# A diffusion step on one core: the latent Hyena transforms split by token parity, expert weights in 4 MB transfers, fewer residual blocks carried into PSUM at the end

### What is the reference?

```python
def fft_long_conv(z, kernel):
    L = z.shape[1]
    zf = jnp.fft.rfft(z.astype(jnp.float32), n=2 * L, axis=1)
    kf = jnp.fft.rfft(kernel, n=2 * L, axis=0)
    return jnp.fft.irfft(zf * kf[None], n=2 * L, axis=1)[:, :L].astype(z.dtype)
...
def expert_choice_ffn(h, p):
    B, L, D = h.shape
    tok = h.reshape(B * L, D)
    cap = EC_CAPACITY * (B * L) // N_EXPERTS
    aff = jax.nn.softmax((tok @ p['w_router']).astype(jnp.float32), axis=-1)
    gate, idx = lax.top_k(aff.T, cap)
    xe = tok[idx]
    hid = jax.nn.silu(jnp.einsum('ecd,edf->ecf', xe, p['w_gate'])) * jnp.einsum('ecd,edf->ecf', xe, p['w_up'])
    ye = jnp.einsum('ecf,efd->ecd', hid, p['w_down']) * gate[..., None].astype(tok.dtype)
    out = jnp.zeros_like(tok).at[idx.reshape(-1)].add(ye.reshape(-1, D))
    return out.reshape(B, L, D)
...
    x = layer_norm(ALPHA * x + gate2 * ffn, p['ln2_g'], p['ln2_b'])
```

### What does the change do?

The latent tokens are split into even and odd ones. Each parity gets its own forward matmuls over 128 frequencies, and VectorE forms sums and differences for both halves of the spectrum (new tiles `odd_c`, `odd_s` by ScalarE's copies; new `half_products`); the inverse makes even and odd positions separately, 128 columns each instead of 256, and the scaling writes them back in order. The mirrored tables (`f_mir`, second half of `i256`) go. From expert 1 on, two neighbouring slots are filled by one 4 MB transfer and waited for and released as a pair, except the last four slots. The down weights' rows lie differently over the partitions. At the end, only tile 0 is carried in ahead of the last expert's sums; the carries of tile 1 stand in `last_sums`. Tile 2's norm stays in PSUM by pieces of 512 columns until its last step.

```diff
         kSr = view(Y + 2048, 2, 512)
         kSs = view(Y + 3072, 2, 512)
         kSc = view(Y + 6656, 2, 512)
-        f256 = view(Y + 4096, 2, 2, LS)
+        f256 = view(Y + 4096, 2, 2, P)
+        odd_c = view(Y + 4608, 512)
         f128 = view(Y + 5120, 2, LC)
-        i256 = view(Y + 5376, 2, 2, LS)
+        i256 = view(Y + 5376, 2, LS)
         i128 = view(Y + 6400, 2, LC)
         ktmp2 = view(Y + 7680, 512)
 
...
 
 
+        def paired(n):
+
+            return N_EXP + 12 <= n < N_ALL - 4
+
         def n_dmas(n):
 
+            if paired(n):
+                return 1 - (n - N_EXP) % 2
             return 2 if n < N_OUT and stream[n][0] in ("o", "ad") else 1
 
...
         hy_col = lambda part, c: COL_HY + part * HY + c * 256
+
...
-                    sp.wait_ge(used[n % RING], n // RING)
+                    s0, two = n % RING, paired(n)
+                    if two and j % 2:
+                        continue
+                    sp.wait_ge(used[s0], n // RING)
+                    if two:
+                        sp.wait_ge(used[s0 + 1], n // RING)
+                    dst = ring[:, s0:s0 + 1 + two, :].rearrange("p a b -> p (a b)")
                     if j < 8:
                         w, k0 = (w_gate_v, w_up_v)[j // 4], 4 * (j % 4)
-                        sp.dma_start(slot(n, 4, FF), w[:, e, k0:k0 + 4, :]).then_inc(full[n % RING], 16)
+                        dst, src = dst.rearrange("p (a b) -> p a b", b=FF), w[:, e, k0:k0 + 4 + 4 * two, :]
                     else:
-                        sp.dma_start(slot(n, 2, D), w_down_v[:, e, j - 8]).then_inc(full[n % RING], 16)
+                        k0 = 2 * (j % 2)
+                        dst = dst.rearrange("p (a b) -> p a b", b=D)
+                        src = w_down_v[:, e, j // 2 - 4, k0:k0 + 2 + 2 * two]
+                    sp.dma_start(dst, src).then_inc(full[s0], 16)
 
             for ready, count, tile, half in (("out_ready", 1, 0, 0), ("out_ready", 2, 0, 1), ("out_mid", 1, 1, 0),
...
             pool.wait_ge(st_kv, 32)
-            pool.dma_start(f256, tab_f).then_inc(ld_dft, 16)
+            for half in range(2):
+                for odd in range(2):
+                    pool.dma_start(f256[64 * half:64 * half + 64, :, odd, :], tab_f[odd::2, :, half, 0:P]).then_inc(ld_dft, 16)
             pool.dma_start(f128, consts["dft"][:, 1024:1280].rearrange("p (c k) -> p c k", c=2)).then_inc(ld_dft, 16)
-            pool.dma_start(i256[:, :, 0, :], tab_i[:, :, 0, :]).then_inc(ld_dft, 16)
+            pool.dma_start(i256, tab_i[:, :, 0, :]).then_inc(ld_dft, 16)
             pool.dma_start(i128, consts["dft"][:, 2304:2560].rearrange("p (c n) -> p c n", c=2)).then_inc(ld_dft, 16)
 
...
             load_spec_lat(0, ld_sl)
             load_bada(3)
-            pool.wait_ge(S["pq_done"], 2)
+            pool.wait_ge(S["pq_done"], 1)
+            load_spec_ctx(1, ld_sc)
+            pool.wait_ge(S["pq_done"], 4)
             load_spec_lat(1, ld_sl)
-            pool.wait_ge(S["pq_done"], 3)
-            load_spec_ctx(1, ld_sc)
 
             pool.wait_ge(S["hyT_done"], 8)
...
+                if paired(n):
+                    n -= (n - N_EXP) % 2
                 pe.wait_ge(full[n % RING], filled[n])
 
...
+                            tok = slice(LC + tile - 1, NT, 2) if tile else slice(0, LC)
+                            mm = pe.transpose(ps[first + tile][:, b * P:(b + 1) * P], zT[:, 4 * c + b, tok], ident)
                     mm.then_inc(S["zt_ps"], 1)
-                    x0_more(8 + 8 * c)
+                    x0_more(KD)
 
                     pe.wait_ge(S["zt_done"], 3 * (c + 1))
-                    pe.wait_ge(ld_dft, 64)
-                    pe.wait_ge(S["mir_done"], 1)
-                    if c:
-                        pe.wait_ge(S["y_done"], 4)
-                    for fb in range(2):
-                        for cs in range(2):
-                            for pb in range(2):
-                                mm = pe.matmul(ps[2 * fb + cs][:, :], (f256[:, cs, pb, 0:P], f_mir[:, cs, pb, :])[fb], z_tok[:, 1 + pb, :],
-                                               start=(pb == 0), stop=(pb == 1))
-                        mm.then_inc(S["zf_ps"], 1)
+                    pe.wait_ge(ld_dft, 112)
                     for cs in range(2):
                         mm = pe.matmul(ps[4 + cs][:, :], f128[:, cs, :], z_tok[:, 0, :], start=True, stop=True)
                     mm.then_inc(S["zf_ps"], 1)
-                    x0_more(8)
-
-                    pe.wait_ge(S["pq_done"], 3 * c + 2)
-                    for b in range(4):
-                        for cs, src in enumerate((spP, spQ)):
-                            for fb in range(2):
-                                pe.matmul(ps[b][:, LC:NT], src[:, fb, b * P:(b + 1) * P], i256[:, cs, fb, :],
-                                          start=(cs == 0 and fb == 0), stop=(cs == 1 and fb == 1))
-                    pe.wait_ge(S["pq_done"], 3 * c + 3)
+                    if c:
+                        pe.wait_ge(S["y_done"], 4)
+                    for cs in range(2):
+                        for odd in range(2):
+                            mm = pe.matmul(ps[2 * cs + odd][:, :], f256[:, cs, odd, :], z_tok[:, 1 + odd, :],
+                                           start=True, stop=True)
+                    mm.then_inc(S["zf_ps"], 1)
+                    x0_more(KD)
+
+                    pe.wait_ge(S["pq_done"], 4 * c + 2)
                     for b in range(4):
                         for cs in range(2):
-                            mm = pe.matmul(ps[b][:, 0:LC], sp_c[:, cs, b * P:(b + 1) * P], i128[:, cs, :],
-                                           start=(cs == 0), stop=(cs == 1))
-                        mm.then_inc(S["yT_ps"], 1)
+                            pe.matmul(ps[b][:, 0:LC], sp_c[:, cs, b * P:(b + 1) * P], i128[:, cs, :],
+                                      start=(cs == 0), stop=False)
+                    for cs, src in enumerate((spP, spQ)):
+                        pe.wait_ge(S["pq_done"], 4 * c + 3 + cs)
+                        for b in range(4):
+                            for odd in range(2):
+                                c0 = LC + odd * P
+                                mm = pe.matmul(ps[b][:, c0:c0 + P], src[:, odd, b * P:(b + 1) * P], i256[:, cs, odd::2],
+                                               start=False, stop=(cs == 1 and odd == 1))
+                            if cs:
+                                mm.then_inc(S["yT_ps"], 1)
...
             def last_sums():
+                pe.wait_ge(S["comb_done"], NE)
                 pe.wait_ge(S["ye_half"], 1)
                 last_scatter(0, 0)
                 last_scatter(0, 2)
                 pe.wait_ge(S["ye_done"], NE)
                 last_scatter(0, 1)
                 last_scatter(0, 3)
-                last_scatter(1, 0)
-                last_scatter(1, 2)
-                for u in (1, 3):
+                for u in (0, 2, 1, 3):
                     carry_in(1, u)
                     last_scatter(1, u)
...
                     for b in range(4):
-                        c0 = b // 2 * 256 + b % 2
-                        mm = pe.transpose(ps[2][:, b * P:(b + 1) * P], hid[:, c0:c0 + 255:2], ident)
+                        mm = pe.transpose(ps[2][:, b * P:(b + 1) * P], hid[:, b:b + 509:4], ident)
...
+                    if e == NE - 1:
+                        carry_in(0, 0)
                     pe.wait_ge(S["hT_done"], e + 1)
-                    if e == NE - 1:
-                        pe.wait_ge(S["comb_done"], NE)
                     for j in range(8, 12):
...
                         release(mm, n)
                         if e == NE - 1 and j < 11:
-                            for tile, u in (((0, 0), (0, 2)), ((0, 1), (0, 3)), ((1, 0), (1, 2)))[j - 8]:
-                                carry_in(tile, u)
+                            carry_in(0, (2, 1, 3)[j - 8])
...
-            act.wait_ge(ld_dft, 64)
-            for cs in range(2):
-                for odd in range(2):
-                    act.activation(i256[:, cs, 1, odd::2], i256[:, cs, 0, odd::2], ACT.Copy,
-                                   scale=-1.0 if odd != cs else 1.0)
-                ins = act.activation(f_mir[:, cs], f256[:, cs, :, LS - 1:P - 1:-1], ACT.Copy)
-            ins.then_inc(S["mir_done"], 1)
-            for i in range(8):
+            def odd_copies(c):
+                act.wait_ge(S["zf_ps"], 2 * c + 2)
+                act.activation(odd_c, ps[1][:, :], ACT.Copy)
+                act.activation(odd_s, ps[3][:, :], ACT.Copy).then_inc(S["zo_done"], 1)
+
+            x0_mid(0)
+            x0_mid(1)
+            odd_copies(0)
+            x0_mid(2)
...
+            def half_products(a, b, cs, op, out):
+
+                for fb in range(2):
+                    zr, zs = ((z_tok[:, 0, :], z_tok[:, 1, :]), (odd_c, odd_s))[fb]
+                    ch.inc(dve.tensor_tensor(out[:, fb, :], zr, (a, b)[cs][:, fb, :], ALU.mult))
```

(126 more changed lines are left out.)

### Where does the old version spend its time?

One profiled execution on the slowest core, in us unless ns is written; L12 is line 12 of the kernel. 1 busy time (PEld: TensorE's weight loads), 2 busy tenths in 40 slices (PEclk: granted clock), 3 DMA queues, 4 the chain that ended last, 5 costly groups with the idle time before them and its releaser, 6 DMA issues.

```text
span 2279.3 us, 18554 instructions
## 1 busy us (share of the span) xinstructions
PE 2146.2 (94%) x8142; PEld 1033.2 (45%) x8142; DVE 785.5 (34%) x1072; ACT 133.7 (6%) x280; POOL 64.2 (3%) x101
## 2 busy tenths in 40 slices
PE   5999999999999999999999899999999999988886
PEld 2455455556555555555444543333333333322222
DVE  4321365645537668610123512222211222221114
ACT  1111310000000000000000100000000000000000
POOL 1010000010000001000100000000000000000001
PEclk9899999999999999999999899999999999999998
DMA  9983036642256566772798499999999999999993
GB/s 345 375 332 111 0 113 222 210 134 97 100 177 221 213 228 244 258 249 83 284 384 329 167 388 428 427 427 428 428 427 428 429 427 427 428 427 428 428 427 155
DMA packets 159035, 674.22 MB, mean 296 GB/s; under 512 B 8241, under 2 KB 84747, under 8 KB 123561
## 3 DMA queue, kind: packets, MB, share of 16 engines
q1 hardware_dynamic: 152642, 650.02, 72.2%
q0 software_dynamic: 5408, 19.79, 2.3%
q10 hardware_dynamic: 904, 3.22, 0.4%
HBM read 666.48 MB, written 6.52 MB: 295 GB/s over the span
## 4 chain that ended last, share of the span: by engine, by line
PE 68%; DMA 27%; DVE 4%; issue 1%; ACT 0%; ACTq 0%; DVEq 0%
PE ps L780 15%; DMA ring<-in_w_up_dram 13%; DMA ring<-in_w_gate_dram 13%; PE ps L989 9%; PE ps L1190 7%; PE ps L795 7%; PE ps L810 7%; PE ps L710 4%; PE ps L1024 3%; PE ps L587 2%; PE ps L599 1%; PE ps L552 1%; PE ps L1166 1%; PE ps L930 1%; PE ps L655 1%; DMA arena<-in_hy_filt_freq_dram 1%
## 5 line engine op out<-in xcount | busy, mean ns | idle before, releaser
L989 PE MATMUL ps<-ring,arena 128*64 128x512 f32 (+1 forms) x2048 | 468.7, 601 | 36.7 <-DMA ring<-in_w_gate_dram 26.5
L780 PE MATMUL ps<-arena,ring 128*128 128x384 f32 x1024 | 331.9, 486 | 0.0
L989 PEld LDWEIGHTS ps<-ring,arena 128*64 128x64 f32 (+1 forms) x2048 | 140.6, 137 | 354.3 <-issue 258.6
L1433 DVE SCALAR_TENSOR_TENSOR arena<-ring,arena 128x2048 f32<-128x2048 f32 x120 | 282.2, 2352 | 53.6 <-DMA ring<-in_w_ada_dram 48.8
L780 PEld LDWEIGHTS ps<-arena,ring 128*128 128x128 f32 x1024 | 194.3, 190 | 137.5 <-issue 2.6
L1912 DVE TENSOR_TENSOR arena<-ps,arena 128x512 f32<-128x512 f32 x180 | 116.0, 686 | 390.7 <-PE ps L930 390.7
L1024 PE MATMUL ps<-ring,arena 128*64 128x512 f32 x1024 | 226.1, 595 | 11.1 <-DMA ring<-in_w_down_dram 8.6
L810 PE MATMUL ps<-ring,arena 128*128 128x512 f32 x384 | 168.5, 598 | 3.1 <-DVE arena L1727 3.1
L795 PE MATMUL ps<-arena,ring 128*128 128x384 f32 x512 | 166.4, 486 | 0.0
L1190 PE MATMUL ps<-arena,ring 128*128 128x384 f32 x512 | 165.6, 486 | 0.0
L1024 PEld LDWEIGHTS ps<-ring,arena 128*64 128x64 f32 x1024 | 71.1, 137 | 153.4 <-issue 131.2
(11 more groups left out here) (304 smaller groups left out, 1361.2 us busy)
## 6 DMA issues: line engine op xcount, KB each, us to landing
ring<-in_w_gate_dram SPq DMA_DIRECT2D x64, 2048.0 KB, 23.4
ring<-in_w_up_dram SPq DMA_DIRECT2D x64, 2048.0 KB, 24.8
ring<-in_w_down_dram SPq DMA_DIRECT2D x64, 2048.0 KB, 25.6
ring<-in_w_ada_dram SPq DMA_DIRECT2D x32, 2048.0 KB, 14.3
ring<-in_w_in_dram SPq DMA_DIRECT2D x29, 2048.0 KB, 8.5
ring<-in_w_out_dram SPq DMA_DIRECT2D x24, 2048.0 KB, 12.2
ring<-in_w_ada_dram SPq DMA_DIRECT2D x32, 1024.0 KB, 15.6
ring<-in_w_o_mla_dram SPq DMA_DIRECT2D x8, 1024.0 KB, 11.2
```

Source lines behind the costliest of these rows:

```text
L780: mm = pe.matmul(ps[j][:, 0:NT], w[:, k, j * P:(j + 1) * P], hT[:, k, :], start=(k == 0), stop=(k == KD - 1))
L989: mm = pe.matmul(ps[j // 4][64 * half:64 * half + m, :], xe_w[g % 2][:, c0:c0 + m], w[:, k4, half * 512:(half + 1) * 512], start=(k == 0), ...
L1433: ins = dve.scalar_tensor_tensor(sums[:, c, :], w[:, j, :], col, sums[:, c, :], ALU.mult, ALU.add)
```

### How fast was the old version?

| what | value |
|---|---|
| median of 3 executions | 2279.92 us (2279.8 to 2284.39) |
| the profiled execution: its time, its span | 2281.06 us, 2279.3 us |
| TensorE busy (PE) | 2146.2 us, 94% |
| VectorE busy (DVE) | 785.5 us, 34% |
| chain that ended last | PE 68%, DMA 27%, DVE 4% |
| PE waiting for gate, up and down weights | 26.5, 9.5 and 8.6 us in all |
| last DMA piece of the chain, up weights of expert 15 | 2194.70 us, 25.68 us long |
| a gate or up slot late in the experts: its matmuls, the scatter behind it | 3.65 us, 1.13 us |
| pieces of the chain at the end: two carries behind a down slot; one carry, or one scatter, among the last sums | 1.92 us; 1.05 us each |
| last norm of tile 2: first operation to the last one's end | 2265.10 us to 2272.74 us |

### What was expected?

TensorE was taken to bound Hyena, transfers the experts, TensorE then VectorE the end. 2279.9 - 11.5 (Hyena) + 3.3 (end worse in sum) gave some 2271.5 us; predicted 2271, range 2262 to 2278.

### Faster or slower?

Change in run time: -0.49%.

The changed kernel took 2272.53 us (median of 6, 2270.03 to 2277.16) where the kernel before took 2280.9 us (median of 6 beside it, 2279.8 to 2286.66). The ratio is 0.9951 with a 95% interval of 0.994 to 0.9963, that is about 11.2 us less (8.4 to 13.7). With the new end alone, six of ten runs took 2278.5 to 2280.7 us and four 2285.6 to 2287.2, so a median of few runs depends on how many fell into each clump.

What follows compares the result with a forecast made beforehand.

Steps and rivals of the forecast that it cites:

- the gain in Hyena: Hyena transforms: 6.7 us saved per half of the channels, 13.4 in all; 11.5 us left after waits, passing to the end.
- the 4 MB transfers: Expert weights: same byte rate, perhaps 1 to 2 us better in all, taken back by the paired ring's coarser start.
- TensorE sets the pace there: Hyena transforms: TensorE runs almost without a gap, the weight ring cannot run ahead, so 11.5 us saved reaches the end.
- The forward transform: Hyena, per half of the channels: latent forward transform falls from 16 passes in 7.03 us to 8, about 3.5 us.
- The inverse: Hyena, per half of the channels: keeps 32 passes but of 128 columns; 7.07 us become 3.9.
- the wait: Hyena: TensorE waits only about 1 us per half for the end of VectorE's chain, given twice the filler.
- VectorE's chain: Hyena: grows to 6 context operations, 4 combinations and 16 more at about 0.7 us, some 18.5 us.
- the last pair costs 4.9 us: Last two up slots arrive together: slot 6 with its scatter, 4.8 us, comes after the landing; +4.9 us.
- carries that left the down slots: End of the kernel: three carries of 0.96 us leave the last expert's down slots, -2.9 us.
- the sums that now alternate with carries: End: tile 1's four sums alternate with carries, two new at 1.05 us each; two scatters take 1.05 each; +3.2 us.
- tile 2's norm in PSUM: End: tile 2's last shifts, 4.88 us before, become four pieces of about 0.7 us from PSUM, some -1.9 us.
- The strongest way to be slower: Experts: held pairs empty the transfer queue once per expert, 1 us times 15, near 2286 us; slower by over 0.2%: 0.06.

### Why was the prediction right, and where it was off?

The kernel became 11.2 us faster by the ratio (0.9951, 0.994 to 0.9963), 2272.53 us. 2271 us had been forecast, with a range of 2262 to 2278 and a chance of 0.80 for faster. The sum of the terms was -8.2 us; from the 2279.9 it started from that makes 2271.7, where 2271.5 was written. Two terms were off, in opposite directions: the gain in Hyena was 2 us smaller, the 4 MB transfers brought some 4.6 us that had been put at nothing. Compared stage by stage, the profiled executions differ by 11.2 us, while the medians of the timed runs (2280.9 and 2272.53) differ by only 8.4; that the forecast lies within 2 us of the measured time is therefore in part luck.

**The main cause is the Hyena stage, as forecast.** The forecast said that TensorE sets the pace there, so that what it saves reaches the end. The stage went from 121.1 to 111.7 us, -9.4, and with the parity split alone the kernel took 2273.72 us, ratio 0.9958 (0.9945 to 0.9971), with every later stage as long as before to 0.2 us. All but some 2 us of the change's gain is this.

**Its size was forecast as -11.5** (by its own terms, 13.4 saved less 1 us of waiting per half, -11.4). The forward transform went from 7.03 to 3.60 us per half, as forecast (3.5). The inverse went from 7.07 to 4.10 instead of 3.9. The term mis-sized most is the wait: some 1 us per half had been given to TensorE waiting for VectorE's last product, and it was 1.68. The forecast of VectorE's chain was right (18.5 us, measured 18.2), but by the trace a short convolution ahead of it holds its start (512.95 us) until 0.8 us after the context tokens' matmuls have ended (512.18); no run took it away. So the stage gained 2 us less.

**That the 4 MB transfers bring nothing by themselves was the step that failed.** The forecast was the same rate, perhaps 1 to 2 us better in all, which a coarser start takes back: 0 in sum. The rate rose from 428 to 430 GB/s between 1540 and 2180 us, with 9688 packets for 18929. The coarser start is there (369 GB/s for 428 between 1350 and 1370 us, some 2.8 us) but smaller than the gain: counted from the experts' first matmul, the last up weights were used from 910.1 us on instead of 914.7, -4.6 us. In the first 900 us counted so, 382.05 MB had been moved instead of 380.50; at 430 GB/s that is 3.6 of the 4.6 us, and the last 1 us stays open, as does what raises the rate.

**That the last pair costs 4.9 us was right, and it hides that gain.** The forecast was that the last two up slots now arrive together, so that the first of them is worked on behind the landing. From the landing of the last up weights to the end of the last up matmul it takes 8.4 us instead of 3.7, +4.6. So the stage from the gates to the last up matmul is as long as before, 1623.4 us for 1623.3, and with the 4 MB transfers put alone into the kernel before it took 2284.95 us, a ratio of 1.0004 (0.9993 to 1.0015). Two runs show that it is the coarseness of the pairs in the last expert. With only the last two up slots single nothing came back (0.3 us), because TensorE takes 4.65 us per slot where a transfer takes 4.9, and so keeps nearly all of the lag that the pair before had given it. With all twelve slots of the last expert single, 3.9 us came back (914.5 us from the experts' first matmul to the end of the last up matmul, for 918.4), and the kernel took 2270.76 us.

**The end came out within 0.3 us.** -2.9 for carries that left the down slots was -2.7 in the trace; +3.2 for the sums that now alternate with carries was +3.5; -1.9 for tile 2's norm in PSUM was -2.0; the store behind it ended 0.6 us sooner. -1.6 was forecast in sum, -1.9 measured. The norm's gain is not one of PSUM as such: it was priced against two shifts that took 4.88 us, and in the same trace the same two took 2.48 us for tile 0; of tile 2's, the second alone took 3.36 us while GpSimd's add ran beside it. Against 2.48 us, four pieces of 0.7 would have gained nothing. Alone the new end gave 2280.1 us, a ratio of 0.9995 (0.9984 to 1.0007), too small to be told from nothing without the trace.

**The strongest way to be slower**, a transfer queue that runs empty in each expert, did not occur: the DMA engines were at nine tenths or more in every fortieth of the span from the 25th to the 39th. The rate fell clearly below that of before only at the start of the paired transfers. The Trainium skill, "DMA: Bandwidth & Descriptors", section "Where 436 GB/s comes from", puts the ceiling of the 16 ports into SBUF at 435.2 GB/s. The room above 428 GB/s would be 1.7%, an estimate from that page's figure, and this trace agrees, with 430 GB/s over 640 us just below it. The same section says that for transfers from HBM the HBM side binds, at about 358 GB/s; these weights came from HBM at 430 GB/s with one core at work, and the measurement decides.

### What carries over to other kernels?

Ask of each stage who sets its pace before you price a saving there: TensorE's 9.4 us in Hyena counted whole, while the transfers' 4.6 us were spent again by their own coarseness. Before you take an instruction's time as a price, look at the same instruction elsewhere in the trace: two shifts took 4.88 us in one place and 2.48 in another. Where transfers and matmuls take nearly the same time per block (4.9 and 4.65 us here), a lag from one coarse transfer lasts for many blocks; joined transfers should end early enough before the last block for single ones to work it off (here eight gate and up slots were enough, two were not). Compare stages between landmarks in the two traces, not spans: the first 480 us, which the change leaves alone in all but some table loads and copies, differ by up to 7.5 us between executions, most of the change's 11.2.

### What did the runs show of the hardware?

With each 4 MB transfer cut into one for the partitions 0 to 63 and one for 64 to 127, issued one behind the other, the weights moved at half the rate, 215 GB/s for 430, with the same size of packets (32 KB) and all 16 DMA engines shown as busy; the kernel took 3114.83 us in its one execution. The Trainium skill, "SBUF — State Buffer", section "Door 1: The DMA port swizzle (why `[64,N]` ≈ `[32,N]`)", says that the rate depends on how many of SBUF's 16 ports the partitions reach, and that adding 64 to a partition's number is what moves it to the other of its cluster's two ports. By that rule the partitions 0 to 63 reach half of the ports and 64 to 127 the other half; the trace agrees, with 215 for 430 GB/s. No run here shows why the two halves did not run side by side.

In the same run TensorE's granted clock fell to 0.72 to 0.77 of full speed (a mean between the levels of 1.2 and 2.4 GHz) between 1360 and 1500 us, while it waited for weights: it was busy for 59 of the last 100 us.

```profile
1360.00:1400.00 40.00, 21.21 (x76) 6.64 (x76) 3.87 (x6) 0.60 (x1) 0.00 (x0) 0.77 1.00 209
1400.00:1500.00 100.00, 59.22 (x207) 21.81 (x207) 8.85 (x14) 0.49 (x1) 0.00 (x0) 0.72 1.00 210
```

(Columns: the stretch, its length, busy time of PE, PEld, DVE, ACT and POOL with their instructions, granted clock, DMA share, GB/s.)

VectorE's shift of 1024 columns from SBUF to SBUF took 1.28 us at its shortest and 3.36 us while a GpSimd add of 1024 columns ran beside it; that add took 3.20 us, where the operation before it, of the same size, took 2.35. In two more kernels with the old end the two shifts of tile 2 took 4.87 and 4.86 us, so it was not chance. In the changed kernel the pieces of 512 columns that VectorE read from PSUM took 0.7 us each, though GpSimd worked beside them too. No run took the GpSimd add away: that it is the cause is not shown.

The other surprise is how much the first 480 us vary from execution to execution, along with the granted clock: 479.8 us with a clock of 0.80 between 34 and 62 us in the kernel before, 487.3 with 0.65 in the kernel with only the new end, whose code is the same up to there. The changed kernel lies with the second, 487.0 us with 0.70. That stretch is not all of it: two more executions had 0.82 and 0.81 there and 0.87 between 62 and 90 us, where the kernel before had 0.93, and took 483.3 and 483.0 us.
